# Attention stage: projections in column chunks, products in two banks, a third probability buffer, another block order

### Which function is being tuned?

```python
def shared_kv(x, p):
    h = rmsnorm(x, p["norm_kv_g"])
    proj = jnp.einsum("btd,de->bte", h, p["w_kv"])
    k = proj[..., :hd].reshape(bsz, t, N_HEADS, HEAD_DIM)        # 16 heads of 64
    v = proj[..., hd:2 * hd].reshape(bsz, t, N_HEADS, HEAD_DIM)
    logf = jax.nn.log_sigmoid(proj[..., 2 * hd:] + p["b_forget"])
...
def fox_attention(x, p, j, k, v, fk, fq, kpos, qpos):
    h = rmsnorm(x, p["norm_b_g"][j])
    q = jnp.einsum("btd,de->bte", h, p["w_q"][j]).reshape(bsz, t, N_HEADS, HEAD_DIM)
    ...
    def one_block(args):                                         # 128 queries
        q_blk, fq_blk, pos_blk = args
        s = jnp.einsum("bqhd,bkhd->bhqk", q_blk, k) * scale
        s = s + fq_blk[..., :, None] - fk_t[:, :, None, :]
        s = jnp.where(kpos[None, :] <= pos_blk[:, None], s, -jnp.inf)
        pr = jax.nn.softmax(s, axis=-1)
        return jnp.einsum("bhqk,bkhd->bqhd", pr, v)
    ...
    return x + jnp.einsum("bte,ed->btd", o, p["w_o"][j])
```

### What was edited?

Projections go by column chunks: for each of Q, K and V three chunks of 352 columns one after the other, each over all eight 128-row steps, alternately in banks 3 and 4, and VectorE evicts each chunk by itself. `STEPS` counts steps of three matmuls where `KSTEPS` counted steps of nine (72 against 24 in all). Products go alternately to bank 5 and bank 2, and a product waits for the addition two back instead of one back. The odd head's bias goes to a raw-weight buffer, and to its own semaphore; the next pair's even bias is loaded when the odd head begins. In the last pair the probabilities have a third buffer, also a raw-weight buffer, and loads of the later output weights wait for it. The blocks of a head come in the order 7 6 3 2 5 4 1 0. Some splits and evictions move to other slots.

```diff
-BLOCKS = [7, 6, 1, 0, 5, 4, 3, 2]
+BLOCKS = [7, 6, 3, 2, 5, 4, 1, 0]
 UNIT_OF = [None] + [(h, i) for h in range(2) for i in BLOCKS]
-SPLIT_SLOTS = [1, 7, 14]
+HI_SLOTS = [3, 7, 13]
+LO_SLOTS = [4, 7, 14]
 Q_SLOT, K_SLOT = 11, 15
 
-KSTEPS = [2, 1, 1, 1, 2, 1] + [1] * 6 + [2, 1, 1, 1, 1, 2, 2]
+STEPS = [4, 3, 2, 4, 5, 4, 3, 4, 3, 4, 3, 5, 4, 4, 3, 4, 3, 5, 5]
+CHUNKS = [(r, ch) for r in range(3) for ch in ((2, 1, 0) if r == 2 else (0, 1, 2))]
...
         O_ps = psum[:, 2, :]
+        A_ps = [psum[:, 3, 0:CH], psum[:, 4, 0:CH]]
         T_alt = psum[:, 3:5, :].rearrange("p a b -> p (a b)")
+        O_odd = psum[:, 5, :]
         T_ps = psum[:, 6:8, :].rearrange("p a b -> p (a b)")
...
-            return O_ps[:, 2 * P * (d % 2):2 * P * (d % 2 + 1)]
+            return (O_ps if d % 2 else O_odd)[:, 0:2 * P]
+
+        def sb(c, v):
+            if c < NHP - 1:
+                return SB[:, v % 2, :]
+            return (SB[:, 0, :], SB[:, 1, :], WR[:, (J_O + 1) % 2, :])[v % 3]
+
+        def bias_of(c, v):
+            if v == 0:
+                return DM
+            if v <= NQB:
+                return NF
+            return NF_last if c == NHP - 1 else WR[:, (J_QKV + 3 * c + 5) % 2, :]
...
                 wait(sp, s_read, u0)
-                sp.dma_start(NF[:, :], ins["nf"][2 * hp, :].partition_broadcast(P)).then_inc(nf_ld, 16)
+                if c == 0:
+                    sp.dma_start(NF[:, :], ins["nf"][0, :].partition_broadcast(P)).then_inc(nf_ld, 16)
...
                     sp.wait_ge(k_out, 16 * NHP)
                 else:
+                    sp.wait_ge(w_ready, J_QKV + 3 * c + 6 + 6 * t)
+                sp.dma_start(bias_of(c, 1 + NQB)[:, 0:SEQ],
+                             ins["nf"][2 * hp + 1, :].partition_broadcast(P)).then_inc(nf_odd, 16)
+                if not last:
                     sp.wait_ge(s_read, u0 + 1 + NQB)
-                sp.dma_start((NF_last if last else NF)[:, :],
-                             ins["nf"][2 * hp + 1, :].partition_broadcast(P)).then_inc(nf_ld, 16)
+                    sp.dma_start(NF[:, :], ins["nf"][2 * hp + 2, :].partition_broadcast(P)).then_inc(nf_ld, 16)
...
             over_pairs(sp, pair)
+            sp.wait_ge(t_done, UNITS * NHP - 2)
             for d in range(1, KT):
                 load_weights(sp, ins["wo"][d], J_O + d)
...
                         queries_hi(c, t, 1)
-                    if v == 3:
+                    if v == (3 if c == NHP - 1 else 4):
...
-                    if v in SPLIT_SLOTS and c < NHP - 1:
-                        hi_weights(act, *jq(4 + SPLIT_SLOTS.index(v)))
+                    if v in HI_SLOTS and c < NHP - 1:
+                        hi_weights(act, *jq(4 + HI_SLOTS.index(v)))
...
-                steps = [] if last else [(r, k) for r in range(3) for k in range(KT)]
+                steps = [] if last else [(n, k) for n in range(len(CHUNKS)) for k in range(KT)]
+
+                def bank_free(n):
+
+                    if n < 2:
+                        pe.wait_ge(acc_read, J_QKV + 3 * (c + 1) + 6 * t)
+                    elif n % 3 == 1:
+                        pe.wait_ge(acc_read, J_QKV + 3 * (c + 1) + n // 3 + 6 * t)
+                    else:
+                        pe.wait_ge(qkv_rd, 6 * c + 2 * ((n - 2) // 3) + (n - 2) % 3 + 1 + 12 * t)
 
                 def project():
 
-                    if not steps:
-                        return
-                    r, k = steps.pop(0)
+                    n, k = steps.pop(0)
+                    r, ch = CHUNKS[n]
                     first = J_QKV + 3 * (c + 1) + r
+                    if n % 3 == 0 and k == 0:
+                        pe.wait_ge(w_ready, first + 1 + 6 * t)
                     if k == 0:
-                        pe.wait_ge(w_ready, first + 1 + 6 * t)
-                        pe.wait_ge(acc_read, first + 6 * t)
-                    mm = k_step(k, 1, first % 2, XH, XL, KT)
+                        bank_free(n)
+                    wh = WH[:, first % 2, k * P:(k + 1) * P]
+                    wl = WL[:, first % 2, k * P:(k + 1) * P]
+                    for w, y, part in ((wh, XH, 0), (wh, XL, 1), (wl, XH, 2)):
+                        mm = nc.tensor.matmul(A_ps[(c + n) % 2], w, y[:, k, ch * CH:(ch + 1) * CH],
+                                              start=(k == 0 and part == 0), stop=(k == KT - 1 and part == 2),
+                                              skip_group_check=True)
                     if k == KT - 1:
-                        mm.then_inc(job_done, 1)
+                        mm.then_inc(job_done if n % 3 == 2 else qkv_mm, 1)
...
                     pe.wait_ge(pt_lo, (UNITS - 1) * c + v + 2 * (UNITS - 1) * t)
-                    if d == 0:
+                    if d == 1:
                         pe.wait_ge(o_half, PVS * c + 1 + 2 * PVS * t)
-                    wait(pe, o_read, NQB * c + d + 2 * NQB * t if c or d else 0)
+                    elif c or d:
+                        pe.wait_ge(o_read, NQB * c + d - 1 + 2 * NQB * t)
...
+                            pe.wait_ge(o_read, NQB * NHP - 1)
...
-                    for _ in range(KSTEPS[v]):
+                    for _ in range(STEPS[v]):
                         project()
...
+            def chunk_in(c, t, n, out):
+
+                r, ch = CHUNKS[n]
+                if n % 3 == 2:
+                    dve.wait_ge(job_done, J_QKV + 3 * (c + 1) + r + 1 + 6 * t)
+                else:
+                    dve.wait_ge(qkv_mm, 6 * c + 2 * r + n % 3 + 1 + 12 * t)
+                cols = slice(ch * CH, (ch + 1) * CH)
+                nc.vector.tensor_tensor(out[:, cols], A_ps[(c + n) % 2], RS[:, cols], ALU.mult
+                                        ).then_inc(acc_read if n % 3 == 2 else qkv_rd, 1)
+
             def v_in(c, t):
 
-                dve.wait_ge(job_done, J_QKV + 3 * c + 3 + 6 * t)
-                wait(dve, v_t, 2 * c + 4 * t)
-                wait(dve, v_out, 16 * c + 32 * t)
-                scaled(dve, 1, VS[:, :]).then_inc(acc_read, 1)
+                if c == 0:
+                    dve.wait_ge(job_done, J_QKV + 3)
+                    scaled(dve, 1, VS[:, :]).then_inc(acc_read, 1)
+                    return
+                chunk_in(c - 1, t, 7, VS)
+                chunk_in(c - 1, t, 8, VS)
...
-                    bias = DM if v == 0 else NF_last if c == NHP - 1 and v > NQB else NF
-                    wait(dve, t_done, u0 + max(v - 1, 0))
-                    if v in (1, 1 + NQB):
-                        dve.wait_ge(nf_ld, 16 * (2 * c + 1 + (v > 1)) + 64 * t)
+                    wait(dve, t_done, u0 + max(v - 2 if c == NHP - 1 else v - 1, 0))
+                    if v == 1:
+                        dve.wait_ge(nf_ld, 16 * (c + 1) + 32 * t)
+                    if v == 1 + NQB:
+                        dve.wait_ge(nf_odd, 16 * (c + 1) + 32 * t)
...
-                        SB[0:rows, v % 2, 0:n], S_ps[0:rows, 0:n], bias[0:rows, 0:n],
+                        sb(c, v)[0:rows, 0:n], S_ps[0:rows, 0:n], bias_of(c, v)[0:rows, 0:n],
...
                             normalise(v - 1)
+                        if v >= 6 and v % 2 == 0:
+                            add_halves(c, t, (v - 6) // 2)
                         if v == UNITS + 1:
                             o_split_lo(0)
-                        if v == UNITS + 3:
-                            o_split_lo(1)
-                        if v >= 6 and v % 2 == 0:
-                            add_halves(c, t, (v - 6) // 2)
                         if 3 <= v <= UNITS + 1:
                             probs_lo(v - 2)
-                        spread(v)
+                        if v == 2:
+                            queries_lo(c, t, 1)
+                        if v == 3:
+                            keys_lo(c, t, 1)
                     return
                 for v in range(UNITS + 1):
                     if v < UNITS:
                         maximum(v)
-                    if v - 1 in SPLIT_SLOTS:
-                        lo_weights(dve, J_QKV + 3 * c + 4 + SPLIT_SLOTS.index(v - 1), 6, t)
-                    if v == 5:
-
-                        dve.wait_ge(job_done, J_QKV + 3 * c + 4 + 6 * t)
-                        scaled(dve, 1, QS[:, :]).then_inc(acc_read, 1)
-                    if v < UNITS:
                         normalise(v)
-                    if v == 12:
-
-                        dve.wait_ge(job_done, J_QKV + 3 * c + 5 + 6 * t)
-                        dve.wait_ge(k_out, 16 * (c + 1) + 32 * t)
-                        scaled(dve, 1, KS[:, :]).then_inc(acc_read, 1)
                     if v == 0:
                         values_lo(c, t)
                     if v >= 2:
                         probs_lo(v - 1)
                     if v >= 5 and v % 2:
                         add_halves(c, t, (v - 5) // 2)
-                    spread(v)
+                    if v == 2:
+                        queries_lo(c, t, 1)
+                    if v in (3, 5, 8):
```

(28 more changed lines are left out.)

### What did one profiled run look like?

How to read it: one execution, slowest core, us unless ns; L and a number is a source line. 1 busy time by engine, 2 the same in 40 slices (tenths; PEclk the granted TensorE clock), 3 DMA queues, 4 the chain that set the end, 5 groups by cost and what they waited for, 6 DMA issues and landing times.

```text
span 2827.6 us, 40913 instructions
## 1 busy us (share of the span) xinstructions
PE 2733.9 (97%) x16951; PEld 2656.2 (94%) x16951; DVE 1393.3 (49%) x1905; ACT 833.0 (29%) x1270; POOL 119.4 (4%) x82
## 2 busy tenths in 40 slices
PE   8999999999999999999989999889999999999998
PEld 8999999999999999988888888779999999999998
DVE  6876354244244244455667556564542442442444
ACT  6765321111111112333444344452210110211121
POOL 1000100000000000300000000002000000000000
PEclk9999999999999999999999999899999999999999
DMA  3112111111111111133222232211111111111112
GB/s 131 42 45 99 41 53 37 55 46 42 50 45 42 50 45 43 51 106 94 77 76 75 84 98 84 68 45 46 45 39 53 46 39 54 45 44 49 45 44 79
DMA packets 91331, 166.32 MB, mean 59 GB/s; under 512 B 18066, under 2 KB 55154, under 8 KB 91026
## 3 DMA queue, kind: packets, MB, share of 16 engines
q1 hardware_dynamic: 91154, 163.72, 19.0%
HBM read 141.60 MB, written 13.70 MB: 55 GB/s over the span
## 4 chain that ended last, share of the span: by engine, by line
PE 86%; DVE 6%; ACT 3%; issue 3%; DMA 1%; DVEq 0%; SPq 0%; ACTq 0%
PE psum L368 77%; DVE SB L1656 2%; PE psum L1211 2%; PE psum L1179 1%; PE psum L1193 1%; PE psum L1152 1%; ACT SB L906 1%; PE psum L1134 1%; DVE PTL L1674 1%; DMA NF<-nf_scratch 1%; ACT PTH L921 1%; DVE SB L1666 1%; DVE X L1634 1%; DVE WL L359 0%; DVE X L1777 0%
## 5 line engine op out<-in xcount | busy, mean ns | idle before, releaser
L368 PE MATMUL psum<-XH,WH 128*128 128x352 f32 x2904 | 641.6, 329 | 12.4 <-DVE KS L471 6.3
L368 PE MATMUL psum<-XL,WH 128*128 128x352 f32 x2904 | 626.9, 324 | 0.0
L368 PE MATMUL psum<-XH,WL 128*128 128x352 f32 x2904 | 626.7, 323 | 0.0
L350 ACT ACTIVATE WH<-WR 128x1024 fp32r<-128x1024 f32 (+2 forms) x217 | 215.3, 992 | 1032.3 <-PE psum L368 1020.7
L368 PEld LDWEIGHTS psum<-XH,WH 128*128 128x128 f32 x2904 | 489.2, 189 | 16.1 <-issue 14.5
L368 PEld LDWEIGHTS psum<-XH,WL 128*128 128x128 f32 x2904 | 497.2, 187 | 1.6
L368 PEld LDWEIGHTS psum<-XL,WH 128*128 128x128 f32 x2904 | 493.5, 188 | 1.6
L1529 DVE TENSOR_TENSOR X<-psum,X 128x1056 f32<-128x1056 f32 x63 | 79.2, 1258 | 371.1 <-PE psum L368 371.1
L359 DVE TENSOR_TENSOR WL<-WR,WH 128x1024 fp32r<-128x1024 f32 (+2 forms) x217 | 246.0, 1134 | 9.0 <-ACT WH L350 8.9
L368 PE MATMUL psum<-FYH,WH 128*128 128x352 f32 x1134 | 245.3, 324 | 0.0
L368 PE MATMUL psum<-FYH,WL 128*128 128x352 f32 x1134 | 244.4, 323 | 0.0
(11 more groups left out here) (238 smaller groups left out, 3173.3 us busy)
## 6 DMA issues: line engine op xcount, KB each, us to landing
WR<-in_wfi SPq DMA_DIRECT2D x96, 512.0 KB, 3.5
WR<-in_wfo SPq DMA_DIRECT2D x64, 384.0 KB, 3.1
WR<-in_wa SPq DMA_DIRECT2D x24, 512.0 KB, 3.6
WR<-in_wqkv SPq DMA_DIRECT2D x24, 512.0 KB, 4.6
X<-in_xT SPq DMA_DIRECT2D x16, 528.0 KB, 5.6
CC<-in_ck SPq DMA_DIRECT2D x128, 64.0 KB, 1.8
CC<-in_cv SPq DMA_DIRECT2D x128, 64.0 KB, 2.0
NF<-nf_scratch SPq DMA_DIRECT2D x15, 512.0 KB, 4.9
```

The lines of the kernel that those rows point to most:

```text
L350: nc.scalar.activation(WH[:, par, 0:n], WR[:, par, 0:n], ACT.Copy).then_inc(w_hi, 1)
L368: mm = nc.tensor.matmul(psum[0:m, 3 * slot + c, 0:CH], w, x[:, k, c * CH:(c + 1) * CH], start=(k == 0 and part == 0), stop=(k == nk - 1 an ...
```

### How long did it take before?

| | |
|---|---|
| time, median of 3 runs | 2831.93 us (2825.86 to 2833.48) |
| profiled execution, its own time | 2829.43 us |
| profiled execution, its span | 2827.6 us |
| mean granted TensorE clock | 0.988 |
| TensorE busy | 2733.9 us (97%) |
| VectorE busy | 1393.3 us (49%) |
| ScalarE busy | 833.0 us (29%) |
| GpSimd busy | 119.4 us (4%) |
| mean busy share of the DMA engines | q1 19.0%, instruction queues 0.3% |

### Did it help?

New time over old: 1.0159, so slower.

The changed kernel takes 2874.4 us (median of 4 runs, 2869.48 to 2881.08) against 2829.81 us (2825.86 to 2833.48) for the kernel before in the same comparison: a ratio of 1.0159, 95% interval 1.0133 to 1.0185. It is 45 us slower.

What follows compares the result with a forecast made beforehand. TensorE was taken to set the attention stage's pace, so only gaps and clock could pay: about 23 us from gaps, 5 in the last pair, 2 from clock, less 4 of costs, net 26, giving 2806 us (2790 to 2824).

Steps and rivals of the forecast that it cites:

- the sum's cost term: Attention stage, VectorE: more, smaller evictions and their new waits were to cost 4 us against the gains.
- the 7 us that two chunk banks were to win: Projections in the attention stage: two banks for chunks read one by one save perhaps 7 of 9.2 us of eviction waits.
- The way to the other side that the prediction named: Seven pairs: TensorE waits about 0.7 us for each of nine late-evicted chunks, 44 us; ends near 2846 us; slower: 0.05.
- Two banks for products: Products in the attention stage: one bank written while the other is added up, winning nearly all of 10.4 us.
- The bias loaded ahead: Logits and transposes: odd head's bias loaded early, with finer projection spread, wins 6 us, half of 8.4 and 4.6 us.
- the forecast gain of 26 us: Whole kernel: net gain after costs, giving 2806 us; faster by over 0.3% was given 0.82.
- The last pair: Last pair, without projections: third probability buffer and separate product banks win 5 of 15 us of TensorE idle time.
- The clock: Last pair: clock granted at 0.91 and 0.97; fewer gaps were to add 2 us of gain.

### Why was the prediction wrong?

**The cause.** The change slowed the kernel by 45 us, and VectorE's order within a slot is why: the eviction of Q and the weight splits, which ran right behind the maximum while ScalarE took the exponential, and the eviction of K, which ran ahead of the low probabilities, were put at the end of the slot, behind the normalisation and the low probabilities. With the six evictions of Q and K chunks and two of the three splits of a pair put right behind the maximum, and all else of the change kept, the kernel took 2829.5 us, 1.0007 times the time before (0.9996 to 1.0018). The same late order given to the kernel before, alone, made it 34.6 us slower (2863.1 against 2828.4 us).

**The step that failed** was the sum's cost term: "more, smaller evictions on VectorE, and their new waits: 4 us", and beside it the 7 us that two chunk banks were to win of 9.2 us of waits for evictions. It took it that with two banks one chunk would be written while the other was read. But a chunk's bank is free only when VectorE has come to it: chunk 0 of the fourth pair, finished by a matmul that began at 1514.34 us, was evicted at 1528.32 us, and TensorE stood 1.02 us before chunk 2, which takes the same bank. TensorE's waits for evictions rose from 10.7 to 35.5 us in seven pairs instead of falling by 7 us. With three banks in place of two (and the products back in one) those waits were gone and the kernel took 2852.2 us; with the evictions early and still two banks it took 2848.1 us. The Trainium skill says in "PSUM — Partial Sum Buffer", Summary: rules for kernel authors, "Evacuate promptly". The page gives room as the reason; here 35.5 us of waits, which early evictions cut to 6.8 us, were the price of not doing so.

**The way to the other side that the prediction named was the right one, given too little chance.** It said that VectorE would come to a chunk only behind the normalisation and the low probabilities, and that TensorE would wait about 0.7 us for each of nine chunks. The trace has five such waits in a pair, 1.0 us each (35.5 us in 35 waits). What that picture lacked was the second half: the two engines held each other up. TensorE, held before a chunk, was late with the transposes; VectorE, waiting for them (2.06 us in slot 4 of the fourth pair), was late with the next maximum; and splits that had been free in the wait for the exponential (84.6 us of such waits before, 112.5 after) now lengthened the slot. With only the evictions early, 2848.1 us, the waits for the maximum still stood at 28.3 us (12.6 before); moving two splits as well won the other 19 us (2829.5 us). The trace of before showed the split in that hole with no idle time behind it, and the diff shows the normalisation moving ahead of it; the two were not put side by side.

**Two banks for products** did what was forecast: 12.2 us of waits for the added halves in seven pairs went to none, and with one product bank again (in the run with three chunk banks) 16.0 us came back. The Trainium skill, same page ("PSUM — Partial Sum Buffer") and section, advises to "Target a **different bank**" for reading PSUM while a matmul runs. No run here reads a bank while it is written; with one bank the kernel makes TensorE wait, and the 12.2 and 16.0 us are what that cost.

**The bias loaded ahead**, which with the finer spread of projections was to win 6 us, brought nothing. VectorE's waits for the bias transfer were 7.3 us in 5 waits before; they are 9.0 us in 4 for the odd head and 1.4 us in one for the even head now. The load stands behind the split of slot 7, so it is issued hardly earlier than it is needed. With evictions and splits early the waits for the odd head's bias are 21.7 us in 7, and TensorE's waits for the maximum are still 22.2 us (12.6 before).

**Even without the late order the forecast gain of 26 us was too large:** the kernel with evictions and splits early gets no further than even (2829.5 against 2828.4 us). Its profile shows why in part. TensorE is idle for 34.8 us in the seven pairs, 8.2 us less than before the change (43.0), but it is busy for 549.1 us where it was busy for 538.2, with as many matmuls. The granted clock goes with it: summed over stretches of 2 us in the seven pairs, what it lacks of full speed is 15.3 us before the change and 29.0 us in this kernel, and its mean over a whole execution was 0.982 to 0.986 in ten runs against 0.985 to 0.990 in thirteen of the kernel before. What lowered the clock was not tried.

**The last pair** was to win 5 us by the third buffer. From its first maximum to its last it took 1.0 us less (52.7 to 51.7 us), but from its first maximum to the end of the program it is 4.8 us more (1012.5 to 1017.3 us): the output projection behind it waits longer for its split operands, 4.8 us against 1.6 us.

**Block order:** the prediction gave it no price, and the old order put back gives 2871.1 us (1.0127 to 1.0163), no difference from the whole change that can be measured.

**The clock** was to give back 2 us and took some. Summed in the same way over the seven pairs, the granted clock falls short of full speed by 15.3 us before and 23.9 us after, so it can account for up to 8.6 us of the 46.0 us lost there; 25.6 us are idle time (43.0 to 68.6 us). The remaining 12 us are listed as busy and were not split further. Part of it is that the matmul ahead of a gap counts with its whole 0.32 us, where another starts 0.16 us behind it otherwise: 94 waits of TensorE in place of 56 make an estimate of 38 x 0.16 = 6 us.

**Still open:** the two splits were not moved without the evictions, so the shares, 26 us for the evictions (2874.4 to 2848.1) and then 19 us for the splits (to 2829.5), hold in that order only. The block order was put back in the changed kernel alone, and not with the evictions and splits early, where it may matter.

### What carries over to other kernels?

In a loop of engines that wait for each other, the place of an instruction within its slot can cost more than its length: ask of every small eviction or split which hole it filled and who waits for what it frees. Two banks let one be written while the other is read only if the reader comes to the first bank before the writer is through the second; compare the writer's time for one chunk with the time until the reader's place in its own queue. When a change moves a wait ahead of independent work, look for the idle time that the work had covered.

### What did the hardware show that was not expected?

The same gap cost the clock in some of the runs and not in others. At the turn of the hardware loop over the pairs TensorE stands 2.0 to 2.5 us with nothing in the profile to wait for. Each fence shows TensorE's last wait of over 0.5 us ahead of the turn, the first matmul behind the turn, and a stretch just behind it (sum, PE, PEld, DVE, ACT, POOL, clock, DMA, GB/s). The kernel before:

```profile
1467.48 0.38 PE L1211 MATMUL psum<-PTH,VV 128*128 128x256 f32 x1 [0.72 <-DVE X L1634]
1478.77 0.69 PE L1130 MATMUL psum<-DFc,SEL 128*64 128x288 f32 x2 [2.22 <-issue]
1480.00:1482.00 2.00, 2.00 (x11) 1.29 (x10) 0.00 (x0) 0.00 (x0) 0.00 (x0) 1.00 0.96 250
```

the kernel before with the late order:

```profile
1476.24 0.38 PE L1211 MATMUL psum<-PTH,VV 128*128 128x256 f32 x1 [0.70 <-DVE X L1634]
1487.76 0.69 PE L1130 MATMUL psum<-DFc,SEL 128*64 128x288 f32 x2 [2.14 <-issue]
1490.00:1492.00 2.00, 2.00 (x6) 1.04 (x5) 0.00 (x0) 0.00 (x0) 0.00 (x0) 0.50 0.90 315
```

the changed kernel:

```profile
1494.48 0.43 PE L1141 MATMUL psum<-XH,WH 128*128 128x352 f32 x1 [0.95 <-DVE VS L1628]
1501.25 0.79 PE L1166 MATMUL psum<-DFc,SEL 128*64 128x288 f32 x2 [2.10 <-issue]
1502.00:1504.00 2.00, 2.00 (x7) 1.02 (x6) 0.00 (x0) 0.00 (x0) 0.00 (x0) 0.50 0.77 260
```

and the changed kernel with evictions and splits early:

```profile
1475.43 0.43 PE L1141 MATMUL psum<-XH,WH 128*128 128x352 f32 x1 [0.94 <-DVE VS L1628]
1482.10 0.69 PE L1166 MATMUL psum<-DFc,SEL 128*64 128x288 f32 x2 [1.99 <-issue]
1482.00:1484.00 2.00, 1.91 (x9) 1.23 (x10) 0.00 (x0) 0.00 (x0) 0.00 (x0) 1.00 1.02 301
```

The clock stayed full behind the turn in the first and the last, and fell to 0.50 (1.2 of 2.4 GHz) in the two between. The sixteen matmuls of the decode logits there took 3.45 us by the chain of waits in the first and the last, 5.14 and 5.04 us in the others. In the first two TensorE had been busy for some 9 us ahead of the turn, but for 0.08 us in the second, and in the last two for 4.7 us behind a wait of the same length. So the last waits ahead of the gap do not decide it; what does stays open.
